# Three own-token projections placed among the last all-token tiles, and ten more weight slots

**Trace summary.** How to read it: one execution, slowest core, us unless ns; L and a number is a source line. 1 busy time by engine, 2 the same in 40 slices (tenths; PEclk the granted TensorE clock), 3 DMA queues, 4 the chain that set the end, 5 groups by cost and what they waited for, 6 DMA issues and landing times.

```text
span 569.6 us, 7143 instructions; the slowest of 8 cores (563.0 to 569.6 us)
## 1 busy us (share of the span) xinstructions
PE 517.1 (91%) x2688; PEld 328.8 (58%) x2688; DVE 291.6 (51%) x480; ACT 187.8 (33%) x329; POOL 95.7 (17%) x60
## 2 busy tenths in 40 slices
PE   1799999999999999999999999999999965999663
PEld 1676656887796746666566877776585312332110
DVE  0911134473306445797836847855977753243211
ACT  3632116325203543533165253322314123222101
POOL 2033113303300312421113331022500000000000
PEclk9999999999999999999999999999999978999999
DMA  8977668447537788744988272187965999999993
GB/s 175 336 236 225 192 188 252 175 125 221 158 139 217 227 273 258 246 157 140 297 255 260 75 221 75 61 242 226 316 227 143 315 344 326 332 328 335 323 322 111
DMA packets 35714, 129.22 MB, mean 227 GB/s; under 512 B 4256, under 2 KB 4512, under 8 KB 35424
## 3 DMA queue, kind: packets, MB, share of 16 engines
q1 hardware_dynamic: 35152, 125.88, 69.4%
q10 hardware_dynamic: 528, 2.88, 2.0%
HBM read 128.48 MB, written 0.26 MB: 226 GB/s over the span
## 4 chain that ended last, share of the span: by engine, by line
PE 73%; DMA 12%; DVE 8%; ACT 3%; issue 2%; POOL 1%; SPq 0%; DVEq 0%; ACTq 0%
PE bank L576 29%; PE bank L625 22%; DMA raw<-in_stream 10%; PE bank L559 8%; PE bank L761 2%; DMA x_seen<-in_x 2%; DVE cv L1178 2%; PE bank L633 1%; PE bank L795 1%; PE bank L778 1%; PE bank L740 1%; PE bank L686 1%; POOL w_lo L524 1%; PE bank L751 1%; PE bank L763 1%
## 5 line engine op out<-in xcount | busy, mean ns | idle before, releaser
L524 POOL TENSOR_TENSOR w_lo<-raw,w_hi 128x1024 fp32r<-128x1024 f32 x38 | 92.8, 2447 | 313.0 <-ACT w_hi L830 313.0
L576 PE MATMUL bank<-h_hi,w_hi 128*128 128x512 f32 (+1 forms) x264 | 105.2, 398 | 1.2 <-issue 1.2
L576 PE MATMUL bank<-h_lo,w_hi 128*128 128x512 f32 (+1 forms) x264 | 102.0, 386 | 0.0
L576 PE MATMUL bank<-h_hi,w_lo 128*128 128x512 f32 (+1 forms) x264 | 101.9, 386 | 0.0
L881 ACT ACTIVATE btmp<-bank 64x512 f32<-64x512 f32 x51 | 29.8, 592 | 150.1 <-PE bank L625 149.8
L625 PE MATMUL bank<-raw,own_st 128*64 128x512 f32 (+1 forms) x288 | 72.8, 598 | 0.0
L1178 DVE SCALAR_TENSOR_TENSOR cv<-xpad,cols,cv 128x512 f32<-128x512 f32 x72 | 70.0, 972 | 2.5
L576 PEld LDWEIGHTS bank<-h_hi,w_hi 128*128 128x128 f32 x264 | 50.4, 191 | 24.3 <-issue 14.1
L576 PEld LDWEIGHTS bank<-h_hi,w_lo 128*128 128x128 f32 x264 | 50.3, 191 | 10.1
L576 PEld LDWEIGHTS bank<-h_lo,w_hi 128*128 128x128 f32 x264 | 50.5, 191 | 8.9
L865 ACT ACTIVATE xpad<-bank 128x512 f32<-128x512 f32 x24 | 14.3, 598 | 102.5 <-PE bank L576 102.5
(11 more groups left out here) (269 smaller groups left out, 633.0 us busy)
## 6 DMA issues: line engine op xcount, KB each, us to landing
raw<-in_stream SPq DMA_DIRECT2D x234, 512.0 KB, 8.6
x_seen<-in_x SPq DMA_DIRECT2D x4, 512.0 KB, 11.4
memT<-in_memT ACTq DMA_DIRECT2D x1, 1024.0 KB, 7.6
mem<-in_mem ACTq DMA_DIRECT2D x1, 1024.0 KB, 9.6
pre_bc<-in_pre SPq DMA_DIRECT2D x1, 512.0 KB, 9.9
x_tok<-in_x_own ACTq DMA_DIRECT2D x1, 256.0 KB, 6.8
post_bc<-in_post ACTq DMA_DIRECT2D x1, 256.0 KB, 9.1
fpost_bc<-in_fpost ACTq DMA_DIRECT2D x1, 256.0 KB, 11.8
```

What stands on the lines that cost most here:

```text
L524: g.tensor_tensor(w_lo[SLOT[n]][:], raw[SLOT[n]][:], w_hi[ORDER[n] % HI_RING][:].bitcast(F32), ALU.subtract).then_inc(sem("lo_pool"), 1)
L576: last = mm(bank[use % 2][:, c], l[:, w], rr[:, k, c], start=k == 0 and j == 0, stop=k == KT - 1 and j == 2)
```

**Starting point.**

- time, median of 2 runs: 570.67 us (570.38 to 570.97)
- profiled execution: its own time, span of its slowest core: 571.31 us, 569.6 us
- spans of the eight cores: 563.0 to 569.6 us
- busy: PE, PEld, DVE, ACT, POOL: 517.1, 328.8, 291.6, 187.8, 95.7 us
- weight slabs: 234, 512 KB each
- chain that ended last: PE 73%, DMA 12%, DVE 8%, ACT 3%

**Computes.**

```python
h = rmsnorm(x, norm_mix_pre)
(hq, hf, hi, hog, sz, sxbc, sdt, xq, gate_logits) = split(h @ w_in)
y_hg  = hgrn2_mixer(hq, hf, hi, hog, ...)          # gated linear recurrence over all earlier tokens
y_ssm = mamba2_mixer(sz, sxbc, sdt, ...)           # depthwise conv of 4 taps, silu, chunked scan,
                                                   # RMSNorm in 8 groups of 256 channels
y_xa  = memory_cross_attention(xq, rmsnorm(mem), w_mem_kv)
gates = sigmoid(gate_logits)                       # 3 x 1024
merged = (gates[0] * (y_hg @ w_br_hg)              # 1024 x 1024
          + gates[1] * (y_ssm @ w_br_ssm)          # 2048 x 1024
          + gates[2] * (y_xa @ w_br_xa))           # 1024 x 1024
x = x + rmsnorm(merged @ w_out, norm_mix_post)
g, u = split(rmsnorm(x, norm_ffn_pre) @ w_ffn_up)  # 1024 x 5632
x = x + rmsnorm((silu(g) * u) @ w_ffn_down, norm_ffn_post)   # 2816 x 1024
```

**Change tried.** Three own-token projections (brhg 1, brssm 1, brxa 1), which stood behind the last all-token tile S 23, are placed at S 18, S 19 and S 21; brxa 0 goes from S 19 to S 20. The stream of weights is stacked in the new order. The ring gets 21 slots beside its first 12, where it got 11: 1 behind the last early projection, 6 behind T xa 0, 1 behind brxa 1, 7 behind S 23 (before 3) and 6 behind sY 7 (before none); they lie in memory whose tiles are then no longer used.

```diff
--- before.py
+++ after.py
@@ -96,13 +96,13 @@
     ("A", "S", 15), ("pm", 0), ("ssmn", 0), ("pm", 1),
     ("A", "S", 16), ("sT", 4), ("B", "wv", 0),
     ("A", "S", 17), ("sY", 4), ("B", "wv", 1), ("T", "ssm", 0),
-    ("A", "S", 18), ("T", "xa", 0), ("B", "brssm", 0),
-    ("A", "S", 19), ("sT", 5), ("B", "brxa", 0),
-    ("A", "S", 20), ("sY", 5),
-    ("A", "S", 21),
+    ("A", "S", 18), ("T", "xa", 0), ("B", "brssm", 0), ("B", "brhg", 1),
+    ("A", "S", 19), ("sT", 5), ("B", "brssm", 1),
+    ("A", "S", 20), ("sY", 5), ("B", "brxa", 0),
+    ("A", "S", 21), ("B", "brxa", 1),
     ("A", "S", 22), ("sT", 6),
-    ("A", "S", 23), ("tailload",), ("sflush",), ("sY", 6), ("B", "brssm", 1), ("ssmn", 1), ("B", "brxa", 1),
-    ("sT", 7), ("T", "ssm", 1), ("B", "brhg", 1), ("sY", 7), ("B", "brssm", 2), ("T", "ssm", 2), ("B", "brssm", 3),
+    ("A", "S", 23), ("tailload",), ("sflush",), ("sY", 6), ("ssmn", 1),
+    ("sT", 7), ("T", "ssm", 1), ("B", "brssm", 2), ("sY", 7), ("B", "brssm", 3), ("T", "ssm", 2),
     ("ssmn", 2), ("B", "brssm", 4), ("B", "brssm", 5), ("T", "mg", 0), ("B", "out", 0), ("T", "mg", 1), ("B", "out", 1),
     ("x2",), ("T", "h2", 0),
 ]
@@ -182,15 +182,16 @@
 
 
 OWN_DONE = max(n for (kind, c), n in LAST_SLAB.items() if kind in ("q", "og", "z", "xq", "gate", "C"))
-XA_DONE = slabs_before(("T", "xa", 0)) - 1
-MORE_RAW = ((OWN_DONE + RAW_RING + 1, 1, OWN_DONE),
-            (XA_DONE + RAW_RING + 4, 6, None),
-            (LAST_SLAB["S", 3 * GROUPS - 1] + RAW_RING + 7, 3, LAST_SLAB["S", 3 * GROUPS - 1]),
-            (LAST_SLAB["brxa", 1] + RAW_RING + 9, 1, LAST_SLAB["brxa", 1]))
+LAST_S = LAST_SLAB["S", 3 * GROUPS - 1]
+MORE_RAW = []
+for _count, _slab, _step in ((1, OWN_DONE, None), (6, None, ("T", "xa", 0)), (1, LAST_SLAB["brxa", 1], None),
+                             (7, LAST_S, None), (6, None, ("sY", GROUPS - 1))):
+    _after = slabs_before(_step) - 1 if _slab is None else _slab
+    MORE_RAW.append((_after + RAW_RING + sum(m[1] for m in MORE_RAW) + 1, _count, _slab, _step))
 SLOT, SLOT_BEFORE, SLOT_USE = [], [], []
 _free, _last, _uses = list(range(RAW_RING)), {}, {}
 for _n in range(NSLABS):
-    for _first, _count, _ in MORE_RAW:
+    for _first, _count, _slab, _step in MORE_RAW:
         if _n == _first:
             _free = [max(_free + [0]) + 1 + i for i in range(_count)] + _free
     _s = _free.pop(0)
@@ -199,7 +200,7 @@
     SLOT_BEFORE.append(_last.get(_s))
     SLOT_USE.append(_uses.get(_s, 0))
     _last[_s], _uses[_s] = _n, _uses.get(_s, 0) + 1
-RAW_SLOTS = RAW_RING + sum(count for _, count, _ in MORE_RAW)
+RAW_SLOTS = RAW_RING + sum(m[1] for m in MORE_RAW)
 
 
 SPLIT = [n for n in range(NSLABS) if SLABS[n][0] in ("f", "S", "V")]
@@ -377,7 +378,9 @@
 
 
         sm_st = Region(V_AT, V_AT + 4)("sm_st", [P, INNER // P, OWN])
-        for i, at in enumerate((W, V_AT + 4, V_AT + 8, V_AT + 12, KI_AT, KI_AT + 4, KI_AT + 8, ACTS + 20, ACTS + 24, ACTS + 28, KI_AT + 12),
+        for i, at in enumerate((W, V_AT + 4, V_AT + 8, V_AT + 12, KI_AT, KI_AT + 4, KI_AT + 8, KI_AT + 12,
+                                ACTS + 20, ACTS + 24, ACTS + 28, HI, HI + 4, HI + 8, HI + 12,
+                                OWN_AT + 6, OWN_AT + 10, AT_AT, AT_AT + 4, Y_AT + 16, Y_AT + 20),
                                RAW_RING):
             raw.append(Region(at, at + 4)(f"raw{i}", [P, SLAB]))
             w_lo.append(Region(at, at + 4)(f"w_lo{i}", [P, SLAB], F32R))
@@ -472,11 +475,11 @@
                 if SLOT_BEFORE[n] is not None:
 
                     sp.wait_ge(sem("slab_used"), SLOT_BEFORE[n] + 1)
-                for first, count, done in MORE_RAW:
-                    if n == first and done is None:
-                        sp.wait_ge(sem("small"), SMALL["T", "xa", 0] + 1)
+                for first, count, slab, step in MORE_RAW:
+                    if n == first and slab is None:
+                        sp.wait_ge(sem("small"), SMALL[step] + 1)
                     elif n == first:
-                        sp.wait_ge(sem("slab_used"), done + 1)
+                        sp.wait_ge(sem("slab_used"), slab + 1)
                 sp.dma_start(raw[SLOT[n]][:], stream[n]).then_inc(sem(f"raw_in{SLOT[n]}"), 16)
 
             load(0)
```

**Forecast.** TensorE, then the weight stream, was taken as the bound. The up projection 10.8 - 2.5 = 8.3 us later plus a 64 us phase ends near 554 us, not 562.5: gain 8.5 to 9 us, forecast 561.8 us, range 557.5 to 567.5.

**Effect.** Change in run time: -0.73%.

The changed kernel takes 566.9 us (median of 11 executions) where the kernel before takes 570.79 us (median of 10): a ratio of 0.9927, 95% interval 0.9915 to 0.994, so about 4.2 us or 0.7% faster. The ratio leaves out the few executions of either kernel in which some cores ran at a lower clock and took longer. The forecast was 561.8 us, with a range of 557.5 to 567.5 us: the time lies inside the range, but the gain is 4.2 us where 8.9 us were forecast. The profiled execution took 566.48 us, with a span of 564.8 us on its slowest core, core 3; the eight spans are 561.0 to 564.8 us.

What follows compares the result with a forecast made beforehand.

Steps and rivals of the forecast that it cites:

- this phase at 64 us: Up and down projections: 66 slabs in 59 us, 3 us of transposes, 1.9 us slow start; 64 us, to about 554 us.
- the 547 us of the forecast: Weight stream's end: 11 us earlier, the stream lands near 547 us and no longer binds.
- what keeps the lead: New slots: nothing while the queue is full, but they hold the stream's 7 to 10 slab lead through the residual's wait.
- 3 x 3.6 = 10.8 us: Last all-token tile: with three projections moved ahead of it, TensorE meets its end about 10.8 us later.
- "no gap" in the tiles: All-token tiles: TensorE has no gap there, while the DMA engines are partly idle, about 11 us of transfer not made.
- The step that failed: Behind the last tile: VectorE sets the pace, and without the moved projections' operations the stretch shortens by about 2.5 us.
- not 8.3: Start of the up projection: 10.8 - 2.5 = 8.3 us later, near 489.9 us instead of 481.55.
- this danger: Behind the last tile: TensorE's gaps, once filled by the projections, open and the clock falls in them.
- the way in which the kernel gets slower: Gaps open, clock falls, stream gains nothing: up to 10.8 us later, less 2.5, 579 us; slower by over 2% 0.04.
- the base of the sum: Last phase before the change: up projection begins at 481.55 us and TensorE ends at 562.5 us.

**Why the forecast gain was twice the measured one.**

What gave the time. The change moves TensorE's last phase, the up and down projections, from waiting for weight slabs to running without a gap. In the trace it took 78.4 us before and 63.4 us after (means of eight cores), 15.0 us less, and TensorE's waits for slabs in it, 12.3 us on the slowest core, are gone. The forecast put this phase at 64 us; that step held. The last slab landed near 551.4 us on the slowest core (DMA share of 0.46 from 551 to 552 us, 0.01 behind it), not at the 547 us of the forecast, but still 6 us ahead of TensorE's end.

Why the stream no longer binds. Three projections of four slabs are used up before the last all-token tile, so their slots refill at a time when the DMA engines had been idle (shares of 0.26 and 0.65 between 420 and 440 us, now 0.99 and 1.00); and the ten more slots let the stream keep this lead through the merge and the residual, when TensorE uses few slabs. Both halves are needed. With the ten slots and the old order the ratio to the kernel before was 1.0013 (0.9979 to 1.0047). With the new order and the old slots the stream stood still for 20.6 us between 440 and 500 us, for lack of a slot, and cores at the full clock were 9.8 us slower than before. The forecast called the slots what keeps the lead; that held, though it had not said how much hangs on them.

What it cost. The three projections put 3 x 3.6 = 10.8 us ahead of the last tile, and its last product came 10.5 us later. Two small things cancel in this: TensorE waits 1.2 us ahead of S 19, and the projection behind S 19 covers a wait for VectorE behind S 20. That wait took 1.4 us on every core before the change, so the forecast's "no gap" in the tiles was not quite right, and it came back, with 1.8 us, when the projection was put back behind the last tile. For the wait ahead of S 19 the program and the trace suggest a reason: a tile's slab is split at most six slabs ahead, that of S 19 now stands nine slabs behind that of S 18, ScalarE made its high part only when brssm 0 was done, GpSimd its low part by 397.64 us, and TensorE began at 397.74 us. No run took it away, so that is argued, not shown.

The step that failed. The forecast said that the stretch from the last tile to the up projection would shorten by about 2.5 us, because VectorE has three projections fewer to gather there; three times three operations of 0.7 us are 6.3 us, and it gave no working that leads from these to 2.5. The stretch grew by 0.8 us instead (from 50.5 to 51.6 us on the slowest cores, from 51.1 to 51.9 us as means). With the last tile 10.5 us later and not 10.8, the up projection began 11.3 us later and not 8.3. The 3.3 us in this stretch are the larger part of what is missing. The runs show three things in place of that step:

1. The order of the steps was changed in this stretch too, and the forecast does not mention it. brssm 2 now stands ahead of sY 7, and VectorE gathers brssm 3 before it makes the table that brssm 4 needs, so TensorE waits 3.1 us ahead of brssm 4, where it had waited 0.40 us there and 1.63 us ahead of brssm 5. With the old order of these steps put back alone, the stretch from the last tile to the output projection fell from 34.4 to 32.5 us. That is the largest part of the 3.3 us, and it leaves the stretch 0.9 us shorter than the 33.4 us before the change, where the forecast had 2.5.
2. The moved projections had filled TensorE's gaps. With one of them put back behind the last tile, 3.6 us of TensorE's work, the stretch to the up projection grew by only 0.5 us. VectorE's work did get shorter, but the stretch is not its work, it is a chain: last tile, convolution, the group's output, the squares, a table load of 1.28 us on ScalarE, the norm, then the transposes. ScalarE's factors came 9.8 us behind the last tile's end (452.5 less 442.7), before the change 10.2 us (441.3 less 431.0). With the gathers off VectorE this chain is 0.4 us shorter.
3. In the open gaps TensorE's clock fell, though this cost little. Before, it stood at 1.00 until 460 us; after, TensorE stood idle from 445.2 to 448.6 us, and the clock was 0.50, that is 1.2 GHz, from 448 to 460 us. brssm 2 took 4.72 us there, where it had taken 2.73 us. Filling the first gap with 15 products whose result nothing uses changed nothing, as the clock then fell in the next. Across the changed kernel's cores the stretch to the output projection was 34.4 us wherever brssm 2 took 4.11 to 4.75 us, and 35.2 and 35.4 us on the two cores where it took 5.39 us: 0.25 us on average. With the old order of the steps the low clock fell on sY 7 instead (3.68 for 1.94 us); what that costs no run separates. The forecast had named this danger, but only for the way in which the kernel gets slower, and not put it in its sum.

The Trainium skill, page "TensorE: Matmul & The Clock Gate", section "Part 1: The HAM clock gate", says that the array's clock is halved when the engine has been idle and restored by sustained work. The granted clock here, 1.00 ahead of the gap, 0.50 behind it and 1.00 again from 462 us, agrees.

The rest of the miss is the base of the sum. It was worked out on the core that ended last before, whose last phase took 81.0 us, while the mean was 78.4 us; the changed kernel's phase is 63.1 to 63.7 us on every core, as TensorE alone sets it. So the saving was 15.0 us on average and not the 17 us that the forecast took from that one core.

Put together as means: 15.0 us won in the last phase, 10.5 us paid ahead of the last tile, 0.8 us paid behind it, 3.7 us left at the last down projection, and 4.2 us (0.9927) in the measured time. One of the three projections put back behind the last tile, into the gap, won 1.2 to 2.1 us more on cores at the full clock, with no wait for a slab: three were more than the lead needed.

**What to carry to other kernels.**

Work moved out of a stretch whose end is set by a chain of dependences does not shorten it by its own time: look first which engine's gap it filled, and what the chain is without it. Order and buffer depth are one change where a stream must be kept busy: early use makes the idle stretch usable, and depth keeps what was won; here the depth alone was worth nothing in time (1.0013), and the early use alone cost 9.8 us. And sum such a forecast over the mean of the cores beside the slowest one, since the phase that is repaired may have made that one slowest.

**What the runs showed of the hardware.**

In the experiments, the clock granted to TensorE in the last phase was 0.81 on some cores and 1.00 on others of the same run, and with it the phase took 74 to 75 us where it takes 63.4 us; the run with idle products in the gap, 500 to 550 us, first core 5, then core 1 (columns as above: 0.83 and 1.00 are the mean clocks):

```profile
500.00:550.00 50.00, 50.00 (x198) 15.41 (x196) 18.37 (x41) 13.12 (x23) 0.00 (x0) 0.83 0.99 331
```

```profile
500.00:550.00 50.00, 49.74 (x236) 16.48 (x234) 20.47 (x46) 14.43 (x26) 0.00 (x0) 1.00 0.95 316
```

In the old order the same low clock hides behind the stream: with the slots alone, core 0 at 0.81 took 77.0 us for the phase and core 6 at 1.00 took 77.7 us. This kernel did not feel that clock as long as it waited for its weights, and does feel it now that it no longer waits. So the gain of 0.7% holds for executions in which the last phase runs at 1.00: the kernel with idle products, as fast as the changed one on cores at that clock, was 1.3% slower than the kernel before on a chip where some cores stood at 0.81. The changed kernel itself was not measured there. The Trainium skill, page "TensorE: Matmul & The Clock Gate", section "Part 1: The HAM clock gate", tells of a peak-current limit that holds a whole die at 13/16 of the clock, 0.81, once three of its cores run dense matmuls. The level agrees. But in the changed kernel's profile all eight cores ran this phase at 1.00, in 63.1 to 63.7 us, so such work does not always bring it on; and with the old order of the steps put back, cores 4 and 5 stood at 1.00 and cores 6 and 7 of the same die at 0.81 (63.0 and 63.9 us against 74.7 and 74.9 us), so it did not hold the whole die.
